# The first tile's selection and the second half's first inputs moved beside the first half's queries, and the gate products split in high and low parts and spaced

## What was changed

Four things. The selection's buffers get a fixed place, so that the first tile's queries go straight from PSUM to `s2`, its scores are made in three places among half A's queries (the fourth at their end), and three of its four groups of heads are selected there on VectorE; the fourth is left to the start of half B. Half B's first weights are loaded, and its input split in high and low parts, at the same place. The gate products take fp32r operands: the scaled one-hot matrix is made twice by ScalarE, from a rounded gate and from what is left of it, and each token has two products in place of one. The groups of gate products are no longer put in bursts behind a selection step but at least 3.9 us apart in the plan, and the sample tile is selected last.

```diff
@@ kernel_program
+        env["select"] = Select(nc, sems, top, consts, env["keys"], env["qt"], env["keys_loaded"], env["q_loaded"])
+        hb_low = place("hb_low", ...); hb_high = place("hb_high", ...)
+        wb, wb_low = (...)
+        wb_loaded = sems(top, "w0_loaded_b", "w1_loaded_b", "w2_loaded_b")
-            output_and_queries(**env, ha=ha, x_at=x_at)
+            output_and_queries(**env, ha=ha, x_at=x_at, hb=hb, hb_high=hb_high, hb_low=hb_low, wb=wb, wb_loaded=wb_loaded)
@@ rwkv_inputs
-                else:
-                    beside.select.on_sync(sp, io, ("query", 0, 1))
-                    for n in range(3):
-                        load(n)
-                for k in range(KD):
-                    S.activation(triple.high[:, k], h[:, k], ACT.Copy).then_inc(h_high, 1)
+                if part.ns:
+                    for k in range(KD):
+                        S.activation(triple.high[:, k], h[:, k], ACT.Copy).then_inc(h_high, 1)
-                for k in range(KD):
+                for k in range(KD if part.ns else 0):
                     dve.wait_ge(h_high, k + 1)
@@ output_and_queries: TensorE
-                for n in range(2, COUNT):
+                def scores(quart):
+                    if quart == 0:
+                        pe.wait_ge(keys_loaded, 16)
+                    pe.wait_ge(q_direct, QJ * (quart + 1))
+                    select.on_tensor(pe, ("scores", 0, quart))
+                for n in range(2, COUNT - 2):
                     for t in range(2):
                         query(n, t)
                     if n <= SAMPLES + 2:
                         turn(n - 2)
+                    if n in SCORED:
+                        scores(SCORED.index(n))
+                query(COUNT - 2, 0)
+                query(COUNT - 1, 0)
+                query(COUNT - 2, 1)
+                scores(NQUART - 1)
+                query(COUNT - 1, 1)
@@ output_and_queries: ScalarE, VectorE, SyncE
+                def direct(n):
+                    act.wait_ge(q_first, n + 1)
+                    S.activation(select.s2[:, n], o.ps[n % 2][:, 0, 0:P], ACT.Copy).then_inc(q_direct, 1)
+                    if n < KD:
+                        S.activation(hb_high[:, n], hb[:, n], ACT.Copy).then_inc(hb_rounded, 1)
+                for group in range(NQUART - 1):
+                    select.group(dve, group)
+                    if group == 0:
+                        for k in range(KD):
+                            dve.wait_ge(hb_rounded, k + 1)
+                            V.tensor_tensor(hb_low[:, k], hb[:, k], hb_high[:, k].bitcast(F32), ALU.subtract)
+                sp.wait_ge(o.o_summed, KD)
+                for s in range(3):
+                    sp.dma_start(wb[s], io["w_in"][s]).then_inc(wb_loaded[s], 16)
@@ plans
-    [("S", 0), ("S", 1), ("S", 2), ("S", 3), ("D", 0), ("S", 4), ("D", 1), ("D", 2), ("D", 3)])]
+    [("S", 0), ("S", 1), ("S", 2), ("S", 3), ("D", 0), ("D", 1), ("D", 2), ("D", 3), ("S", 4)])]
+GATES_APART = 3.9
+    def gate_group(self, now, out):
+        if not self.gates or now < self.gates_at:
+            return 0.0, 0.0
+        self.gates_at = now + GATES_APART
+        ...
+        return 1.45, 0.7 * summed
-    first = [("rows", 0), ("rows", 1), ("scores", 0, 0), ("scores", 0, 1), ("scores", 0, 2), ("scores", 0, 3)]
+    first = [("rows", 0), ("rows", 1), ("group", NQUART - 1)]
@@ peer_up: TensorE
-                            mm = nc.tensor.matmul(g_ps[g % 2][:, t], second[:, g % 2, t], first[:, g % 2, t],
-                                                  start=True, stop=True)
+                            nc.tensor.matmul(g_ps[g % 2][:, t], second[:, g % 2, t], first[:, g % 2, t], start=True, stop=False)
+                            mm = nc.tensor.matmul(g_ps[g % 2][:, t], second[:, g % 2, t], first_low[:, t], start=False, stop=True)
@@ peer_up: ScalarE, VectorE
+                        S.activation(gate_high[:, kind.i % 2], flat_ps[:, 2 * P:3 * P], ACT.Copy).then_inc(gate_split, 1)
+                        if g:
+                            act.wait_ge(g_summed, g)
                         for t in range(GRP):
                             at = g % NGRP * GRP + t
-                            S.activation(first[:, g % 2, t], first[:, g % 2, t], ACT.Copy,
-                                         scale=slots[:, g // NGRP % 2, 2, at:at + 1]).then_inc(first_ready, 1)
+                            S.activation(first_low[:, t], first[:, g % 2, t].bitcast(F32), ACT.Copy,
+                                         scale=slots[:, d % 2, 2, at:at + 1]).then_inc(first_ready, 1)
+                        for t in range(GRP):
+                            at = g % NGRP * GRP + t
+                            S.activation(first[:, g % 2, t], first[:, g % 2, t].bitcast(F32), ACT.Copy,
+                                         scale=gate_high[:, d % 2, at:at + 1].bitcast(F32)).then_inc(first_ready, 1)
+                            V.tensor_tensor(slots[:, d % 2, 2], slots[:, d % 2, 2], gate_high[:, d % 2].bitcast(F32), ALU.subtract)\
+                                .then_inc(gate_low, 1)
```

More of the change, by code:

```diff
@@ L161, in kernel_program @@
         env["keys_loaded"], env["q_loaded"] = sems(top, "keys_loaded", "q_loaded")
+        env["select"] = Select(nc, sems, top, consts, env["keys"], env["qt"], env["keys_loaded"], env["q_loaded"])
+        place = nc.alloc_sbuf_tensor_at
+        hb_low = place("hb_low", [P, KD, TDN], F32R, offset=dense_at)
+        hb_high = place("hb_high", [P, KD, TDN], F32R, offset=dense_at + 4 * KD * TDN)
+        wb, wb_low = ([place(f"{n}_b{s}", [P, KD, P], dt, offset=at)[:] for s, at in enumerate(W_B_AT)] for n, dt in (("w", F32), ("w_low", F32R)))
+        wb_loaded = sems(top, "w0_loaded_b", "w1_loaded_b", "w2_loaded_b")
         env["beside"] = Beside(None, io, {})
@@ L673, in _ @@
                             for k in range(KD):
-                                if n == 0 and t == 0:
+                                if part.ns and n == 0 and t == 0:
                                     pe.wait_ge(h_low, k + 1)
@@ L2264, in _ @@
                         high(n + 2)
+                    if n < COUNT - 1:
+                        direct(n)
+                    if n == COUNT - 2:
+                        direct(n + 1)
+                    if n in SCORED:
+                        select.on_scalar(act, ("scores", 0, SCORED.index(n)))
+                    if n == COUNT - 1:
+                        select.on_scalar(act, ("scores", 0, NQUART - 1))
                     act.wait_ge(q_summed, n + 1)
@@ L2648, in selections @@
 def selections():
-    out, groups = [], []
+    out = []
     for kind in SELECT:
@@ L2656, in selections @@
                 out.append(("finish", kind.m - 1))
[L2657 to L2662, removed]
+    return out + [("finish", NSEL - 1)]
 class Feed:
@@ L2685, in __init__ @@
         self.values = False
+        self.gates_at = 0.0
+        self.gates = []
     def u_tile(self, n):
@@ L2744, in take @@
             return 1.6
-        return 1.45 if e[0] == "gates" else 0.0
+        return 0.0
+    def gate_group(self, now, out):
+        if not self.gates or now < self.gates_at:
+            return 0.0, 0.0
+        self.gates_at = now + GATES_APART
+        summed = 0
+        while self.gates:
+            out.append(self.gates.pop(0))
+            summed += out[-1][0] == "sum_gates"
+            if self.gates and self.gates[0][0] == "gates":
+                break
+        return 1.45, 0.7 * summed
     def issue(self, now, out):
@@ L2849, in plan_beside @@
     now = 0.0
-    first = [("rows", 0), ("rows", 1), ("scores", 0, 0), ("scores", 0, 1), ("scores", 0, 2), ("scores", 0, 3)]
+    for _ in range(STEPS):
+        feed.take(GROUP_COST, [])
+    feed.main.remove(("finish", 0))
+    feed.main.insert(0, ("finish", 0))
+    first = [("rows", 0), ("rows", 1), ("group", NQUART - 1)]
     for cut, gap, room in cuts():
@@ L2869, in plan_beside @@
                 long = STEP_COST[e[2]] if e[0] == "select" else 1.6
-                if not waits and now + long <= end + 0.5:
+                if not waits and (now + long <= end + 0.5 or e == ("finish", 0)):
                     cost = feed.take(now, out)
@@ L2938, in plan_up @@
         cost = feed.dots(now, out)
+        if not cost:
+            cost, long = feed.gate_group(now, out)
+            pe += long
         if not cost and feed.main:
@@ L2943, in plan_up @@
                 cost = feed.take(now, out)
-                if e[0] == "sum_gates":
-                    pe += 1.1
-        now += cost or (0.25 if not feed.main or waits else 0.0)
+        now += cost or 0.25
         now += pieces(now)
@@ new lines, in __init__, with place @@
+        self.at = self.end = SELECT_AT
+        def place(name, shape, dt=F32):
+            t = nc.alloc_sbuf_tensor_at(name, shape, dt, offset=self.end)
+            n = 4
+            for v in shape[1:]:
+                n *= v
+            self.end += n
+            return t
```

(54 more changed lines are left out.)

169 lines of the change are left out of this document (77 added, 92 removed).

## The program it belongs to

```python
def _mixer(h, ...):
    p = h @ lp['w_in']                       # inputs of RWKV and attention
    ...                                      # RWKV scan y_a, attention y_b
    merged = sigmoid(ga) * y_a + sigmoid(gb) * y_b
    return merged @ lp['w_o'], ...

def one_block(xb):                           # PEER, 128 tokens
    q = (xb @ lp['peer_wq']).reshape(128, 8, 2, 128)
    s1 = einsum('bhd,kd->bhk', q[:, :, 0], sub_keys[0])
    s2 = einsum('bhd,kd->bhk', q[:, :, 1], sub_keys[1])
    v1, i1 = top_k(s1, 16); v2, i2 = top_k(s2, 16)
    cand = (v1[..., :, None] + v2[..., None, :]).reshape(128, 8, 256)
    sc, ci = top_k(cand, 16)
    e1 = take_along_axis(i1, ci // 16); e2 = take_along_axis(i2, ci % 16)
    idx = (e1 * 128 + e2).reshape(128, 128)
    gate = softmax(sc).reshape(128, 128)
    act = gelu(einsum('bkd,bd->bk', peer_u[idx], xb))
    return einsum('bk,bkd->bd', gate * act, peer_v[idx])
```

## Baseline

| | |
|---|---|
| median of 3 runs | 3993.56 us (3986.15 to 4000.41) |
| profiled execution, span | 3984.4 us |
| TensorE (PE) busy | 3415.2 us, 86% |
| VectorE (DVE) busy | 2435.9 us, 61% |
| ScalarE (ACT) busy | 1206.3 us, 30% |
| GpSimd (POOL) busy | 1559.1 us, 39% |
| DMA | 1002.92 MB, mean 252 GB/s |
| chain that ended last | PE 36%; DMA 8%; DVE 5%; ACT 2% |

### Its profile

How to read it: one execution, slowest core, us unless ns; L and a number is a source line. 1 busy time by engine, 2 the same in 40 slices (tenths; PEclk the granted TensorE clock), 3 DMA queues, 4 the chain that set the end, 5 groups by cost and what they waited for, 6 DMA issues and landing times.

```text
span 3984.4 us, 60373 instructions
## 1 busy us (share of the span) xinstructions
PE 3415.2 (86%) x23179; PEld 2613.5 (66%) x23179; DVE 2435.9 (61%) x4890; ACT 1206.3 (30%) x2124; POOL 1559.1 (39%) x1308
## 2 busy tenths in 40 slices
PE   5989977887986666777999999999979999989997
PEld 3888836777665664455677777777756666666665
DVE  4743342230787776775587887878747676664345
ACT  3422212232431112213223523535532222222222
POOL 0221100023236662453454554454525555554530
PEclk8999985888998996788999999999989999999998
DMA  5211151324247564757999999999999999999992
GB/s 210 69 60 50 47 219 53 130 78 139 74 120 256 175 193 152 266 197 279 322 342 331 358 356 323 377 326 373 333 344 379 393 395 376 384 391 387 387 346 80
DMA packets 383630, 1002.92 MB, mean 252 GB/s; under 512 B 37129, under 2 KB 135377, under 8 KB 375664
## 3 DMA queue, kind: packets, MB, share of 16 engines
q0 software_dynamic: 150912, 549.52, 37.6%
q1 hardware_dynamic: 232432, 449.49, 31.8%
HBM read 892.33 MB, written 106.55 MB: 251 GB/s over the span
## 4 chain that ended last, share of the span: by engine, by line
PE 36%; DMA 8%; DVE 5%; ACT 2%; issue 1%; SPq 1%; POOL 0%; DVEq 0%; ACTq 0%
PE hid_ps L3377 19%; PE kept_ps L3707 7%; DMA v_raw<-in_v 6%; PE ff_ps L2582 5%; PE score_ps L3707 3%; PE gates_ps L3387 2%; DVE u_rows L2525 1%; ACT first L3421 1%; DVE dl L3774 1%; DVE first L3449 1%; DMA hidden_back<-hidden_saved 1%; DMA qt<-query_saved 1%; DMA v_rows<-in_v,idx_v 1%; DVE w_low L3780 0%; DVE acc L3787 0%
## 5 line engine op out<-in xcount | busy, mean ns | idle before, releaser
L2487 POOL DMA_INDIRECT u_rows<-in_u_rows,idx_u x512 | 657.8, 1285 | 852.3 <-DVE dots L2525 773.5
L2498 POOL DMA_INDIRECT v_rows<-in_v,idx_v x512 | 567.4, 1108 | 416.4 <-PE ff_ps L2582 204.1
L2525 DVE CUSTOM_DVE_ANT_0 u_rows<-u_rows,x_rows 128x1024 f32<-128x1024 f32 x384 | 475.9, 1252 | 29.9 <-DVE acc L3787 10.2
L3377 PE MATMUL hid_ps<-dh,u_high 128*128 128x512 f32 x1152 | 464.2, 403 | 5.2 <-DVE u_low L3460 5.2
L3377 PE MATMUL hid_ps<-dl,u_high 128*128 128x512 f32 x1152 | 462.8, 402 | 0.0
L3377 PE MATMUL hid_ps<-dh,u_low 128*128 128x512 f32 x1152 | 461.5, 401 | 0.0
L3652 ACT ACTIVATE dh<-v_raw 128x1024 fp32r<-128x1024 f32 x128 | 135.8, 1061 | 597.1 <-DMA v_raw<-in_v 384.4
L3707 PE MATMUL kept_ps<-w_high,dh 128*128 128x512 f32 x768 | 313.9, 409 | 0.0
L3707 PE MATMUL kept_ps<-w_high,dl 128*128 128x512 f32 x768 | 306.7, 399 | 0.0
L3707 PE MATMUL kept_ps<-w_low,dh 128*128 128x512 f32 x768 | 305.1, 397 | 0.0
L3460 DVE TENSOR_TENSOR u_low<-u_raw,u_high 128x1024 fp32r<-128x1024 f32 x144 | 176.4, 1225 | 160.0 <-ACT u_high L3402 154.8
(11 more groups left out here) (611 smaller groups left out, 7507.4 us busy)
## 6 DMA issues: line engine op xcount, KB each, us to landing
u_raw<-in_u SPq DMA_DIRECT2D x128, 512.0 KB, 6.6
v_raw<-in_v SPq DMA_DIRECT2D x128, 512.0 KB, 8.4
hidden_saved<-hid SPq DMA_DIRECT2D x128, 256.0 KB, 6.2
gates_saved<-gates SPq DMA_DIRECT2D x32, 1024.0 KB, 7.3
hidden_back<-hidden_saved SPq DMA_DIRECT2D x128, 256.0 KB, 10.3
g_back<-gates_saved SPq DMA_DIRECT2D x64, 320.0 KB, 12.0
slab_late<-in_w_ada SPq DMA_DIRECT2D x16, 1024.0 KB, 7.4
g_back<-gates_saved SPq DMA_DIRECT2D x32, 384.0 KB, 16.3
```

What stands on the lines that cost most here:

```text
L2487: self.nc.gpsimd.indirect_dma_start(self.u[:, n % RU], None, self.io["u_rows"], bass.IndirectOffsetOnAxis(ap=index, axis=axis)).then_inc(l ...
L2498: self.nc.gpsimd.indirect_dma_start(self.v[:, n % RV], None, self.io["v"], bass.IndirectOffsetOnAxis(ap=index, axis=0)).then_inc(self.v_la ...
L2525: V.tensor_tensor_reduce(self.u[:, n % RU], self.u[:, n % RU], self.rows(i), 1.0, 0.0, ALU.mult, ALU.add, accum_out=self.dots[:, i % 2, k: ...
L3377: mm = nc.tensor.matmul(ps[b % 2][:], u[:, b % RING, k], h[:, k], start=at == 0, stop=at == 3 * KD - 1)
```

## Measured

The kernel now needs 0.51% more time.

| | before | after |
|---|---|---|
| median of 10 runs | 3994.59 us | 4016.48 us |
| range | 3985.18 to 4006.1 | 4010.74 to 4023.98 |
| ratio | | 1.0051, 95% interval 1.0038 to 1.0065 |
| span of the profiled execution | 3984.4 us | 4012.6 us |
| TensorE busy | 3415.2 us | 3409.3 us |

A forecast was written before the change was run, and what follows sets the result against it. The prediction took TensorE to set the pace of the second half's expert stage, with DMA nearly full at 0.98. Its terms, 42 + 10 + 25 - 5 = 72 us gained, gave 3921 us, between 3850 and 3990.

The forecast's parts named there:

- TensorE sets the pace of half B's up stage: Second half's expert stage, 1819 to about 2970 us: TensorE's matmuls fill the chain of waits, gate products on that path.
- Only half of the saved TensorE time counts, as DMA is nearly full: Expert stage: of 85 us saved on TensorE, 42 us were counted, as DMA's share is already 0.98.
- The price of a split product: Gate products: about 0.075 us per single-pass product at 128 columns, 0.6 us a group of eight, 50 us saved in all.
- ScalarE scales twice as often and has room: Scaling for the gate products: 163 us more work for ScalarE, which was busy 53.84 in 100 us.
- Spacing the groups of gate products in the plan takes 35 us of idle time away: Ahead of the gate products: spreading groups removes some 35 of TensorE's 42.7 us idle, waiting for ScalarE and VectorE.
- The seam gains 10 us: Between the halves, where TensorE is busy 7.66 of 20 us: inputs prepared earlier take 10 us off.
- Earlier gathers give 25 us: Most of the first selection moves to idle VectorE time, so gathers start earlier and unload DMA-full stages: 25 us.
- The new scores beside the queries cost 5 us: Beside the queries: the new score products and ordering cost 5 us.
- The strongest way to the other side: Gate products: a split product takes 0.25 us, adding 127 us of TensorE work, ending near 4055 us; slower overall given 0.16.

## Review

### Why the prediction was wrong

The prediction was 3921 us, a gain of 72; the kernel took 4016.48 us, a loss of 22 (ratio 1.0051, 1.0038 to 1.0065). The main cause is the split of the gate products (each token's product made twice, from a high and a low part). With it put back to one float32 product a token and all else of the change kept, the kernel took 3954.34 us, ratio 0.9899 (0.9866 to 0.9931): the split costs 61 us, and the rest of the change gains about 40. The second cause is a wait at the start of half B that the forecast did not have: with it mostly taken out and the split kept, the ratio was 0.9998, 21 us better. The two were not taken out together.

- **TensorE sets the pace of half B's up stage (right).** With one float32 product a token its idle time there fell from 50 to 12 us, and the stage took 1073 us in place of 1140.
- **Only half of the saved TensorE time counts, as DMA is nearly full (not borne out).** In that kernel the stage came out 67 us shorter, more than the idle time that went, and DMA's share only rose from 0.94 to 0.95.
- **The price of a split product (wrong).** It was extrapolated from products of 260 and 512 columns to 0.075 us at 128. The trace shows 0.111 us, so a group takes 0.89 us against 0.99, and 128 groups save 13 us, not 50. The 0.130 us taken for 260 columns came from a window at a granted clock of 0.91; at full clock these products start 0.120 us apart (45 steps from 939.51 to 944.92 us, before). So from 260 to 128 columns the spacing falls only from 0.120 to 0.111 us, which a line through wider products misses. The Trainium skill, "TensorE: Matmul & The Clock Gate", section "Back-to-back issue gap", has the spacing of a stream of weight loads and matmuls set by both, and gives about 81 ns for 128 columns. The trace's own 0.111 us is longer still, and the measurement decides; what share of it the weight loads have was not tried.
- **"ScalarE scales twice as often and has room" (the step that failed).** By its busy share ScalarE did have room, 627 of 1142 us. But the work and the wait it brings sit between one group's products and the next. The low part has one buffer, so ScalarE scales group g only when TensorE has finished group g-1. ScalarE's copy of an earlier group's gates out of PSUM stands behind that scaling, and TensorE waits for the copy before it begins group g. ScalarE stood 166.3 us in its wait, and TensorE's idle time in the up stage was 58 us, not the 12 us it has with one product. Where the groups ran on behind the last up product, in the kernel with the gathers held and the second tile's chain spread, a turn of this loop took 5.1 us, with TensorE idle for 3.17 of them. Added alone to the kernel with one product, the wait took the ratio from 0.9899 to 0.9947 (0.9925 to 0.9968), and the second scaling alone to 0.9963 (0.9941 to 0.9984): 19 and 26 of the 61 us, with some 16 us of uncertainty each by these intervals. The remaining 16 us were not separated; that the two act together fits the idle time, 18 and 11 us alone and 46 in the split.
- **Spacing the groups of gate products in the plan takes 35 us of idle time away (right without the split, hidden by it).** The waits ahead of the gate products in the up stage were 42.6 us before, 48.3 after, and 4.0 with one float32 product. How much of the 67 us that the stage gained then comes from the spacing, how much from the new order of the selections and how much from the earlier gathers was not tried apart.
- **The seam gains 10 us (right there, taken back behind it).** The gap between the halves fell by 16 us. But half B's inputs grew from 277.2 to 316.9 us, a wait that the prediction did not name. Of that, 30 us lie between its first and second product: the second tile's two query loads, its scores and the turn of the first tile's experts, all in TensorE's order at one place. With the second tile's chain put later in the plan that pause fell to 12 us, the stage took 295.8 us and the kernel 3998.19 us, ratio 0.9998 (0.998 to 1.0016). The Trainium skill's same page, section "The mechanism", has matmuls start and end in program order; the trace agrees, with 8.17 us of idle TensorE ahead of one score product while the inputs of half B's second product lay ready (their low parts were done by 993.85 us).
- **Earlier gathers give 25 us (not shown).** The lead was there: GpSimd had issued 219 gathers of `u` when the up stage began, 186 before. At the start of the down stage the lead was 6. With the gathers held back to where they stood before, the kernel took 4009.92 us, ratio 1.0033 (1.0012 to 1.0054), no slower than after; but 12 of its groups of gate products stood behind the last up product, so what the lead is worth alone stays open. Their place ahead of the weights' low parts in GpSimd's order was the rival for the longer input stage; it fell, as that stage stayed at 316.0 us. With gathers held and the chain spread together the stage was 292.3 us, yet the kernel took 4032.88 us, as the up stage grew to 1177.0 us: its last 84 us hold 17 groups of gate products and no up product. Why that plan leaves so many to the end is open.
- **The new scores beside the queries cost 5 us (about right).** That stage of half A took 196.8 us in place of 194.5.
- **The strongest way to the other side.** It had a split product cost 0.25 us, and the time at 4055 us. A split product cost 0.111 us; the slowing came through ScalarE.

### What to carry to other kernels

Work given to an engine that is half idle is free only if nothing waits for it at that point: before adding it to a loop between two engines, follow one turn of the loop and ask which buffer makes each wait for the other. When a piece of work moves earlier in a static plan, look at what the plan then pulls forward behind it, since an in-order engine stands in the whole chain, loads included. Take a matmul's price from a row of its own width, or measure one, rather than from a line through wider ones.

### What the runs showed of the hardware

A wait was followed by the lower clock. In the kernel after TensorE had no matmul from 2552 to 2556 us, and the next window shows a granted clock of 0.50, the lower of its two levels (1.2 GHz). The group that ended the pause, and the two windows:

```profile
2556.12 0.45 PE L3470 MATMUL gates_ps<-first,second 128*128 128x128 f32 x1 [4.58 <-ACT gates L3522]
...
2552.00:2556.00 4.00, 0.00 (x0) 0.00 (x0) 4.00 (x16) 2.95 (x10) 2.16 (x2) 0.74 1.03 418
2556.00:2560.00 4.00, 3.88 (x13) 3.52 (x14) 1.99 (x9) 2.36 (x6) 1.88 (x2) 0.50 0.98 357
```

The gate products of that group start 0.21 us apart (2556.37, 2556.58, 2556.79 us), about twice the 0.11 us of a group at full clock (2.4 GHz). Over the up stage the granted clock was 0.98 with the split and 1.00 without, and the 69 us between them divide into 46 us of idle time (58 less 12) and 23 us of longer busy time (1084 less 1061), though the split's products take 13 us less. An estimate of what the lower clock took, from these granted clocks, is 0.02 of 1142 us, about 23 us. It was not separated from the overlapped ends that busy time counts at each pause, so how much of the 23 us of busy time is the clock's stays open.
